# One weight unit in four has its low part made by GpSimd

**Trace summary.** The page is one execution under the profiler, slowest core; times in us unless marked ns, Lnnn a source line. Parts: engine busy times, 40 slices in busy tenths (PEclk is TensorE's granted clock), DMA queues, the critical chain, the costliest instruction groups (busy, mean ns, idle before and its releaser), DMA issues.

```text
span 938.3 us, 15967 instructions; the slowest of 8 cores (924.0 to 938.3 us)
## 1 busy us (share of the span) xinstructions
PE 894.9 (95%) x5741; PEld 717.4 (76%) x5741; DVE 683.7 (73%) x801; ACT 516.4 (55%) x617; POOL 45.0 (5%) x51
## 2 busy tenths in 40 slices
PE   5999999999999999999999999999999999989996
PEld 5999999999999999977677576567666765546563
DVE  5789995457999766467543734888979887988775
ACT  5655552214555443453441434777787767667664
POOL 0000000000000000301036000000000000100000
PEclk9999999999999999999997966999999999999999
DMA  8413323422323271561357179999999999999992
GB/s 231 129 56 110 104 83 102 130 80 90 113 92 110 76 231 41 189 204 54 113 147 207 40 255 334 340 338 336 331 332 343 339 325 338 334 339 334 335 332 94
DMA packets 34940, 190.28 MB, mean 203 GB/s; under 512 B 4561, under 2 KB 4603, under 8 KB 18287
## 3 DMA queue, kind: packets, MB, share of 16 engines
q1 hardware_dynamic: 31600, 175.16, 57.2%
q0 software_dynamic: 3264, 14.12, 4.9%
HBM read 187.91 MB, written 0.89 MB: 201 GB/s over the span
## 4 chain that ended last, share of the span: by engine, by line
PE 78%; DMA 9%; DVE 5%; issue 3%; ACT 3%; SPq 1%; DVEq 0%; ACTq 0%
PE banks L662 12%; PE banks L664 11%; PE banks L663 11%; DMA sb_t_raw<-in_w_t 7%; PE banks L1797 6%; PE banks L1799 6%; PE banks L1798 6%; PE banks L497 6%; PE banks L499 5%; PE banks L498 5%; DVE sb_t_lo L629 2%; DMA sb_x<-in_x 1%; ACT sb_t_hi L623 1%; DMA sb_w_uk<-in_w_uk 1%; PE banks L2036 1%
## 5 line engine op out<-in xcount | busy, mean ns | idle before, releaser
L629 DVE TENSOR_TENSOR sb_t_lo<-sb_t_raw,sb_t_hi 128x2048 fp32r<-128x2048 f32 (+2 forms) x131 | 293.8, 2263 | 54.6 <-ACT sb_t_hi L623 54.3
L623 ACT ACTIVATE sb_t_hi<-sb_t_raw 128x2048 fp32r<-128x2048 f32 (+2 forms) x131 | 247.4, 1897 | 103.4 <-PE banks L664 58.1
L662 PE MATMUL banks<-sb_t_hi,sb_x_hi 128*67 128x512 f32 (+1 forms) x336 | 127.5, 379 | 6.9 <-DVE sb_t_lo L629 6.1
L664 PE MATMUL banks<-sb_t_hi,sb_x_lo 128*67 128x512 f32 (+1 forms) x336 | 126.8, 377 | 0.0
L663 PE MATMUL banks<-sb_t_lo,sb_x_hi 128*67 128x512 f32 (+1 forms) x336 | 126.8, 377 | 0.0
L499 PE MATMUL banks<-sb_a_hi,sb_w_lo 128*128 128x258 f32 x352 | 99.8, 283 | 0.0
L497 PE MATMUL banks<-sb_a_hi,sb_w_hi 128*128 128x258 f32 x352 | 99.5, 283 | 0.2 <-DVE sb_a_lo L1258 0.2
L498 PE MATMUL banks<-sb_a_lo,sb_w_hi 128*128 128x258 f32 x352 | 99.4, 282 | 0.0
L1797 PE MATMUL banks<-sb_sum_hi,sb_w_hi 128*128 128x258 f32 x288 | 82.1, 285 | 3.8 <-DVE sb_gate L1274 2.2
L1798 PE MATMUL banks<-sb_sum_lo,sb_w_hi 128*128 128x258 f32 x288 | 81.4, 283 | 0.0
L1799 PE MATMUL banks<-sb_sum_hi,sb_w_lo 128*128 128x258 f32 x288 | 81.4, 283 | 0.0
(11 more groups left out here) (400 smaller groups left out, 1897.9 us busy)
## 6 DMA issues: line engine op xcount, KB each, us to landing
sb_t_raw<-in_w_t SPq DMA_DIRECT2D x127, 1024.0 KB, 26.0
sb_w_raw<-in_w_group SPq DMA_DIRECT2D x36, 512.0 KB, 4.0
sb_raw<-in_w SPq DMA_DIRECT2D x16, 384.0 KB, 3.8
sb_raw<-in_w SPq DMA_DIRECT2D x16, 320.0 KB, 4.5
sb_raw<-in_w SPq DMA_DIRECT2D x8, 512.0 KB, 7.5
sb_x<-in_x SPq DMA_DIRECT2D x4, 516.0 KB, 11.3
sb_t_raw<-in_w_t SPq DMA_DIRECT2D x2, 768.0 KB, 7.6
sb_t_raw<-in_w_t SPq DMA_DIRECT2D x2, 576.0 KB, 6.4
```

Of the source, the lines that this page charges most:

```text
L623: nc.scalar.activation(t_hi[HI_SLOT[n]][:, 0:chunks * width], t_raw[RAW_SLOT[n]][:, 0:chunks * width], ACT.Copy).then_inc(S("unit_hi"), 1)
L629: nc.vector.tensor_tensor(t_lo[RAW_SLOT[n]][:, 0:chunks * width], t_raw[RAW_SLOT[n]][:, 0:chunks * width], t_hi[HI_SLOT[n]][:, 0:chunks * ...
L662: nc.tensor.matmul(out, token_hi(k), wh, start=first and i == 0, stop=False)
L664: mm = nc.tensor.matmul(out, token_lo(k), wh, start=False, stop=last and i == len(parts) - 1)
```

**Timings so far.**

| what | us |
|---|---|
| median of 3 runs | 939.53 |
| the profiled execution | 939.69 |
| its span, core 3, the slowest | 938.3 |
| spans of the 8 cores | 924.0 to 938.3 |
| VectorE subtractions, all 131 units, mean of one | 2.263 |
| ScalarE roundings, all 131 units, mean of one | 1.897 |
| busy over the span: TensorE | 894.9 |
| busy over the span: VectorE | 683.7 |
| busy over the span: ScalarE | 516.4 |
| busy over the span: GpSimd | 45.0 |

**Computes.**

```python
def half_ffn(x, g, w_gate, w_up, w_down):
    h = rms_norm(x, g)
    return x + 0.5 * ((jax.nn.silu(h @ w_gate) * (h @ w_up)) @ w_down)

def c_mixer(h, buf, w_in, w_conv, w_out):
    bg, cg, u = jnp.split(h @ w_in, 3, axis=-1)
    v = cg * u
    ...
    return (bg * y) @ w_out, ext[:, L:]
...
    for layer in range(DEPTH):
        xp = half_ffn(xp, norm_g[layer, 0], *ffn_a)
        ...
        xp = xp + yp
        xp = half_ffn(xp, norm_g[layer, 2], *ffn_b)
```

**Change tried.** In units 20 and later, every unit whose number leaves 2 when divided by 4 has its low part subtracted by GpSimd (28 units, 130, the last, among them). GpSimd and VectorE count their subtractions on semaphores of their own, and TensorE waits on the one that belongs to the unit. GpSimd waits for the page loads earlier than before, and copies the convolution's rows between unit 94 and unit 98.

```diff
+def pool_takes(n):
+
+    return n >= N_MID + 4 and n % 4 == 2
+
+
+LOW_COUNT = {p: [sum(pool_takes(k) == p for k in range(n + 1)) for n in range(N_T)] for p in (False, True)}
...
-        def unit_lo(n):
-
+        def low_ready(n):
+
+            nc.tensor.wait_ge(*step("unit_lo_pool" if pool_takes(n) else "unit_lo", LOW_COUNT[pool_takes(n)][n]))
+
+        def unit_lo(n, pool=False):
+
+            if pool_takes(n) != pool:
+                return
+            eng, name = (nc.gpsimd, "unit_lo_pool") if pool else (nc.vector, "unit_lo")
             _, _, chunks, width = T_UNITS[n]
-            nc.vector.wait_ge(*step("unit_hi", n + 1))
-            nc.vector.tensor_tensor(t_lo[RAW_SLOT[n]][:, 0:chunks * width], t_raw[RAW_SLOT[n]][:, 0:chunks * width],
-                                    t_hi[HI_SLOT[n]][:, 0:chunks * width], ALU.subtract).then_inc(S("unit_lo"), 1)
+            eng.wait_ge(*step("unit_hi", n + 1))
+            eng.tensor_tensor(t_lo[RAW_SLOT[n]][:, 0:chunks * width], t_raw[RAW_SLOT[n]][:, 0:chunks * width],
+                                    t_hi[HI_SLOT[n]][:, 0:chunks * width], ALU.subtract).then_inc(S(name), 1)
...
-            pool.wait_ge(*step("v_kept_t", 4))
-
             for k in range(PAGES // PAGE_WAIT):
                 pool.wait_ge(*step(f"pages_in{k}", 16 * PAGE_WAIT))
+
+            rows_at = TU0["c_out"] + 4
+            for n in range(N_MID, rows_at):
+                unit_lo(n, True)
+            pool.wait_ge(*step("v_kept_t", 4))
...
+            for n in range(rows_at, N_T):
+                unit_lo(n, True)
...
-                wait("unit_lo", n + 1)
+                low_ready(n)
```

**Estimate beforehand.** The prediction took the weight stream to bound the kernel from 560 us on. It added 2 us of longer tail and 4 us of TensorE backlog to 939.5 us, giving 945.5 us, range 940.5 to 955.

**Effect.** Slower: a run takes 1.3% more time than it did.

With the change the kernel takes 955.27 us (median of 4 runs, 952.14 to 969.92) against 941.71 us for the kernel before (median of 4 runs). The ratio is 1.0133 with a 95% interval of 1.0088 to 1.0179: it is slower by 8 to 17 us. The profiled execution took 953.92 us; its slowest core, core 1, has a span of 952.5 us.

What follows compares the result with a forecast made beforehand.

Steps and rivals of the forecast that it cites:

- The stream sets the pace: From 560 us on, weight loads set the pace, about 12.5 us per four units; one VectorE subtraction fewer removes nothing.
- GpSimd's subtraction takes about 5 us: Three passes over 2,048 elements at 0.8 ns each, from GpSimd's memsets; VectorE's 2.30 us is the lower bound.
- The tail grows by 2 us: At the kernel's end, GpSimd's longer subtraction of unit 130 adds 0 to 3 us, say 2.
- The engines may not read at once: Four units need up to 13.9 us against 12.5; TensorE's backlog stays, 0 to 20 us, likeliest 4; chance half.
- The sum of 945.5 us: Whole kernel: 939.5 us plus 2 for the tail plus 4 for TensorE's backlog, range 940.5 to 955.
- the 939.5 us that the sum started from: Whole kernel: the starting time to which the sum added 2 us of tail and 4 us of backlog.
- Slower by over 0.5%: Whole kernel: outcome given 0.53, against 0.42 for within 0.5% and 0.05 for faster by over 0.5%.
- The way to not slower: Engines overlap freely and GpSimd needs under 4 us, so only the last subtraction shows: 941 us; within 0.5% given 0.42.

**Why the prediction was right on the side and short on the size.**

The main cause: GpSimd's subtraction and VectorE's operations with two SBUF inputs exclude each other, so that the work taken from VectorE came back as waiting, and TensorE could no longer catch up with the weight stream. The change made the kernel 1.3% slower (955.27 us against 941.71, ratio 1.0133, 1.0088 to 1.0179). How far the work is behind the stream is told by the lag, the time from the landing of a weight unit to the start of its rounding (median of the 8 cores): at the last unit, 130, it was 11.3 us where it had been 0.1. With GpSimd filling the same tiles with zeros for the same length, at the same places and with the same waits, but reading nothing, the ratio was 1.0027 (0.9984 to 1.0070), and the median of the cores' spans was 2.5 us longer, where the change made it 13.3 us longer. With GpSimd subtracting a spare tile that nobody waits for, the kernel took some 34 us longer on its median core.

Point by point:

- *The stream sets the pace, and VectorE is not on the path; taking work from it removes nothing.* Right for the kernel before. The last weights landed at 917.5 us after and 920.3 us before (medians of the cores of the profiled executions), and nothing got faster. After, the end hung on TensorE and no longer on the last load.
- *GpSimd's subtraction takes about 5 us, as three passes at a memset's rate.* Near, with some luck. It took 4.60 us when VectorE was not in its way and 5.58 us in the mean; three memsets of the same tile took 5.4 us. The Trainium skill (GPSIMD Engine Reference, section "3.1 Elementwise — side-by-side cycle accounting") has 4,497 ns for an addition of 2,048 float32 on GpSimd and 2,293 ns on VectorE; the trace agrees for the subtraction, with 4.60 and 2.28 us.
- *The tail grows by 2 us, since the last unit is GpSimd's.* Wrong in its reason; that the tail grew at all is luck. The time from the last rounding to the end went from 14.6 to 18.6 us, but with the last units given back to VectorE it was still 18.1. TensorE was three units behind, and the last subtraction was hidden. The tail was priced from the kernel before, at whose end TensorE was waiting for the last load, and this end was no more.
- *The engines may not read at once; a backlog of TensorE would stay, likeliest 4 us.* This is the term that was mis-sized. The mechanism was right: 11.3 us of lag stayed at the end, 8.4 to 16.3 over the cores. The sum counted four subtractions against the stream, in the middle of a feed-forward step, and there the two engines do nearly fit: up to unit 52 the lag went as before. Two things were left out of the sum. In the convolution stage VectorE has chains of short operations that TensorE waits for, and one of 0.44 us took 4.61 us behind GpSimd. From unit 80 to 100 the lag rose by 14.7 us; with the four of GpSimd's units that lie in the convolution left to VectorE it rose by 5.3, so that some 9 us are the sharing's in this stage. And in the last feed-forward step the lag went by 7.9 us in 30 units, where a kernel that has GpSimd in the four units of the convolution only worked off 10.3. The 4.5 us that were left at unit 80 look like the 4 that were forecast, but with the fills, which read nothing, 6.5 us were left there: this part is not shown to come from the shared reads.
- *The sum of 945.5 us, range 940.5 to 955.* The median of all four executions, 955.27 us, lies 0.27 us over the range; the ratio of 1.0133 on the 939.5 us that the sum started from gives 952.0 us, a loss of 12.5 us where 6 were forecast. Slower by over 0.5% was given 0.53, and came. The way to not slower, engines that overlap freely and a subtraction under 4 us on GpSimd, met neither of its two conditions.

The rule itself, from the Trainium skill (SBUF — State Buffer, section "Who interferes with whom"), is that a VectorE instruction with two SBUF inputs contends with a GpSimd instruction that reads SBUF, not with one that only writes it. The traces agree on all three sides: 4.61 us for a 2.28 us subtraction behind GpSimd's subtraction; 2.29 us inside GpSimd's fill; and 0.44 us, as usual, for an operation with one input in PSUM inside GpSimd's subtraction.

In the lag that is left at the end the losses do not add up: with GpSimd on the four units of the convolution alone it was 2.6 us, with all the others alone 5.6, with both 11.3. In the median core's span they nearly do: 3.9 and 9.8 us more than the kernel before, against 13.3 for both. A delay that has been worked off when the last load lands is not wholly free: with GpSimd on units 22 to 82 only the lag ended at 0.1 us, and the median core's span was still 4.4 us longer, as TensorE was units behind at the end. On the slowest core the kernel without the convolution's four units was no faster than the one with all 28 (ratio 1.0191, 1.0135 to 1.0248, from three executions that lie 12 us apart), so how much of the loss the convolution's share is worth there is not settled.

**What to carry to other kernels.**

Before work is moved from VectorE to GpSimd, count what both read from SBUF as if one engine did it: here three subtractions of 2.28 us and one of 4.60 us are 11.4 us of turns where four of 2.28 us were 9.1, so the idle engine made the pair slower. Look not only at the stage's mean load but for short VectorE operations on the path, which a long GpSimd operation can hold up by nearly its whole length (0.44 us became 4.61 here), and for operations with an input in PSUM, which it did not hold up here. Where a stream sets the end, follow the lag of the consumer behind it, unit by unit: it tells which delay is worked off and which one is paid. Look at the time from the last unit to the end beside it, in which a backlog of a few units stays hidden.

**What the runs showed that was not expected.**

A GpSimd operation that nobody waits for cost more than one on TensorE's path: 968.9 us on the median core against 948.5. With all four subtractions left to VectorE, its own row was full (93.1 us of subtractions in 100 us, at 3.04 us each). GpSimd's fill of 128 x 2,048 float32 took 1.811 us and left VectorE's subtraction at 2.286 us, so GpSimd can fill a tile while VectorE subtracts, and neither waits.
